# The chunked scan of a hybrid decoder layer: y turned by DMA, w_out scaled by ScalarE, decayed x made from PSUM

### What is the reference?

```python
# Mamba-2 group, in chunks of 128 tokens
chunk_states = einsum('bcsgn,bcsgep->bcgepn', bm, xdt * decay_out[..., None])   # decayed x
y = (y_diag + y_off) + xh * d_skip
y = y.reshape(b_, l_, 1024) * silu(z)
y_ssm = group_rms_norm(y, ssm_norm_w, 2)
out = einsum('blk,kd->bld', concatenate([y_conv, y_ssm], -1), w_out)            # 2048 -> 1024
```

### What does the change do?

- `yT` and `a_ym_of` go. SyncE issues one transposing DMA of 128x1024 bf16 a chunk (`turn_y`), from a normalized y in two buffers `yn[n % 2]`, between the two loads of `segR`; the second buffer lies in a tensor that is idle then.
- The decayed x is made from the transposed x in PSUM bank 0 instead of its SBUF copy, into two buffers, and ahead of `taps(b)` instead of at the chunk's end. Bank 0 then waits for the copy of x and for the decayed x.
- `scale_wo` moves from VectorE (one instruction a tile) to ScalarE (eight of 128x128 a tile), at other places in the order. The w_out tiles 1 and 2 swap their places in SBUF and are loaded as the conditioning tiles come free.
- The first group of each projection piece waits for the transposes of its four chunks; the load of x piece 2 waits for the last two transposes.

```diff
-                elif c < 3:
+                else:
                     pe.wait_ge(a_xt, c)
-                else:
-                    pe.wait_ge(a_ym, c - 2)
+                    pe.wait_ge(v_xw, c)
...
-            def yT(n):
-                pe.wait_ge(a_yn, 2 * n + 2)
-                pe.wait_ge(*((a_xt, n + 3) if n <= 13 else (a_ym, n)))
-                for kx in range(8):
-                    last = pe.transpose(out=pbb[0][:, kx * 128:(kx + 1) * 128], in_=yn[:, kx * 128:(kx + 1) * 128], identity=identb[:])
-                last.then_inc(p_yT, 1)
...
                 if p == 0:
-                    pe.wait_ge(v_wo, kd + 1)
+                    pe.wait_ge(a_wo, kd + 1)
+                if kd == 0:
+                    pe.wait_ge(*yt_in(4 * p + 2))
+                    pe.wait_ge(*yt_in(4 * p + 3))
...
             def a_sqn_of(n, g):
-                if n >= 1 and g == 0:
-                    act.wait_ge(p_yT, n)
+                if n >= 2 and g == 0:
+                    act.wait_ge(*yt_in(n - 2))
...
+            def scale_wo(kd):                      # ScalarE
+                act.wait_ge(d_f[3 + kd], 16)
+                for k in range(8):
+                    w = wo[kd][:, (8 + k) * 128:(9 + k) * 128]
+                    last = A(w, w, AF.Copy, scale=vecs[:, V_SNWCH + k:V_SNWCH + k + 1])
+                last.then_inc(a_wo, 1)
...
-            def a_ym_of(n):
-                act.wait_ge(p_yT, n + 1)
-                A(YSv[:, :, n * 128:(n + 1) * 128], pbb[0].rearrange("p (k t) -> p k t", t=128)).then_inc(a_ym, 1)
...
+                if c == 15:
+                    scale_wo(0)
                 a_sqc_of(b)
 
             a_rsq_of(31)
+            scale_wo(1)
             a_sqn_of(14, 0)
...
             a_yn_of(14, 1)
-            a_ym_of(14)
+            scale_wo(2)
+            scale_wo(3)
...
             a_yn_of(15, 1)
-            a_ym_of(15)
+            scale_wo(4)
...
+            scale_wo(7)
...
                     conv_out(a - 1)                # VectorE
+                dve.wait_ge(a_xt, c + 1)
+                if c >= 2:
+                    dve.wait_ge(p_st, 2 * c - 2)
+                tt(heads(xw[c % 2]), heads(pbb[0]), bc(wst[:, c * 16:(c + 1) * 16].unsqueeze(2), [128, 16, 64]), ALU.mult).then_inc(v_xw, 1)
                 taps(b)
...
                 conv_out(a)
-                dve.wait_ge(a_xt, c + 1)
-                if c >= 1:
-                    dve.wait_ge(p_st, 2 * m + 2)
-                tt(heads(xw), heads(xTb[c % 2]), bc(wst[:, c * 16:(c + 1) * 16].unsqueeze(2), [128, 16, 64]), ALU.mult).then_inc(v_xw, 1)
...
+            def turn_y(n):                         # SyncE
+                sp.wait_ge(a_yn, 2 * n + 2)
+                sp.dma_start(out=YSv[:, :, n * 128:(n + 1) * 128], in_=yn[n % 2], transpose=True).then_inc(d_yt[n % 2], 16)
...
                     load_segR(c + 1, 0)
+                if c >= 2:
+                    turn_y(c - 2)
+                if c < 15:
                     load_segR(c + 1, 1)
...
-            sp.wait_ge(p_yT, 16)
+            turn_y(15)
+            sp.wait_ge(*yt_in(14))
+            sp.wait_ge(*yt_in(15))
             go(Xt[2].rearrange("p k t -> p (k t)"), x_d[2], d_xin[2])
```

More of the change, by code:

```diff
@@ L166, in build_program @@
         d_wub = [sem(f"d_wub{i}") for i in range(3)]
+        d_yt = [sem(f"d_yt{i}") for i in range(2)]
+        yt_in = lambda n: (d_yt[n % 2], 16 * (n // 2 + 1))
         d_vec, u_pl = sem("d_vec"), sem("u_pl")
@@ L184, in build_program @@
         v_smp, a_smp, p_smp = sem("v_smp"), sem("a_smp"), sem("p_smp")
[L185 to L190, removed]
+        p_g, p_h, p_b, p_q, p_po, p_cbt, p_ad, p_sg, p_xT, p_y, p_st = (
+            sem(n) for n in ("p_g", "p_h", "p_b", "p_q", "p_po", "p_cbt", "p_ad", "p_sg", "p_xT", "p_y", "p_st"))
+        a_gcs, a_bt, a_cbs, a_cB, a_exp, a_rsc, a_sqn, a_rs, a_xt, a_sqc, a_sbf = (
+            sem(n) for n in ("a_gcs", "a_bt", "a_cbs", "a_cB", "a_exp", "a_rsc", "a_sqn", "a_rs", "a_xt", "a_sqc", "a_sbf"))
+        v_tA, v_pf, v_cA, v_mod, v_gb, a_yn, v_out, v_ya, v_sa, v_xw, a_wo = (
+            sem(n) for n in ("v_tA", "v_pf", "v_cA", "v_mod", "v_gb", "a_yn", "v_out", "v_ya", "v_sa", "v_xw", "a_wo"))
         l_g, l_m, l_dec, l_ncp = (sem(n) for n in ("l_g", "l_m", "l_dec", "l_ncp"))
@@ L233, in build_program @@
         segL = [wb(17424 + i * 64, 128) for i in range(2)]
-        xw = wb(9232, 1024)
+        xw = [wb(9232, 1024), snw.bitcast(BF16)[:, 0:1024]]
         Mh = [wb(9744 + i * 512, 1024) for i in range(3)]
@@ L238, in build_program @@
         zs = [wf(14352 + i * 512, 512) for i in range(3)]
-        yn = wb(15888, 1024)
+        yn = [wb(15888, 1024), snw.bitcast(BF16)[:, 1024:2048]]
         CBs = [wf(7940, 256), wf(17168, 256)]
@@ L276, in build_program @@
         sqt = r3(U[:, 10240:14336], 512)
-        wo = [RG[:, 0:2048], RG[:, 6144:8192], RG[:, 8192:10240]] + [U[:, i * 2048:(i + 1) * 2048] for i in range(5)]
+        wo = [RG[:, 0:2048], RG[:, 8192:10240], RG[:, 6144:8192]] + [U[:, i * 2048:(i + 1) * 2048] for i in range(5)]
         first3 = [RG[:, 2048:4096], RG[:, 4096:6144], U[:, 14336:16384]]
@@ L493, in st @@
                     pe.wait_ge(v_sa, 2 * m + 1)
-                mm(pe, pb[2], [(Btok[m % 2][:, g * 128:(g + 1) * 128], xw[:, g * 512:(g + 1) * 512])]).then_inc(p_st, 1)
+                mm(pe, pb[2], [(Btok[m % 2][:, g * 128:(g + 1) * 128], xw[m % 2][:, g * 512:(g + 1) * 512])]).then_inc(p_st, 1)
             def cbt(c):
@@ L571, in pe_program @@
                 seg(c, 3)
-                if c >= 2:
-                    yT(c - 2)
                 if c >= 1:
@@ L601, in pe_program @@
             st(15, 1)
-            yT(14)
             for kd in range(3, 6):
                 o_main(0, kd)
-            yT(15)
             o_main(0, 6)
@@ L613, in ln_mean @@
                 pe.wait_ge(l_acc, 7 * p + 7)
-                pe.wait_ge(*((v_ce, 8 * p) if p else (a_ym, 16)))
+                pe.wait_ge(*((v_ce, 8 * p) if p else (v_xw, 16)))
                 mm(pe, pb[0], [(ones, lsum)]).then_inc(p_mu, 1)
@@ L922, in a_sqn_of @@
             def a_sqn_of(n, g):
-                if n >= 1 and g == 0:
-                    act.wait_ge(p_yT, n)
+                if n >= 2 and g == 0:
+                    act.wait_ge(*yt_in(n - 2))
                 act.wait_ge(l_g, 2 * n + g + 1)
-                A(yn[:, g * 512:(g + 1) * 512], tA[n % 2][:, g * 512:(g + 1) * 512], AF.Square, accum_out=small[:, g:g + 1]).then_inc(a_sqn, 1)
+                A(yn[n % 2][:, g * 512:(g + 1) * 512], tA[n % 2][:, g * 512:(g + 1) * 512], AF.Square, accum_out=small[:, g:g + 1]).then_inc(a_sqn, 1)
             def a_rs_of(n):
@@ L934, in a_rs_of @@
                 A(small[:, 2:4], small[:, 2:4], AF.Exp, scale=-0.5).then_inc(a_rs, 1)
+            def scale_wo(kd):
[4 more added lines that the diff above has]
+                last.then_inc(a_wo, 1)
             def a_yn_of(n, g):
                 act.wait_ge(a_rs, 2 * n + 2)
-                A(yn[:, g * 512:(g + 1) * 512], tA[n % 2][:, g * 512:(g + 1) * 512], AF.Identity, scale=small[:, 2 + g:3 + g]).then_inc(a_yn, 1)
-            def a_ym_of(n):
-                act.wait_ge(p_yT, n + 1)
-                A(YSv[:, :, n * 128:(n + 1) * 128], pbb[0].rearrange("p (k t) -> p k t", t=128)).then_inc(a_ym, 1)
+                A(yn[n % 2][:, g * 512:(g + 1) * 512], tA[n % 2][:, g * 512:(g + 1) * 512], AF.Identity, scale=small[:, 2 + g:3 + g]).then_inc(a_yn, 1)
             for c in range(16):
@@ L980, in act_program @@
                 a_exp_of(c, 3)
-                if c >= 2:
-                    a_ym_of(c - 2)
                 a_rsq_of(a)
@@ L1003, in act_program @@
             a_yn_of(15, 1)
-            a_ym_of(15)
+            scale_wo(4)
+            scale_wo(5)
+            scale_wo(6)
+            scale_wo(7)
             act.wait_ge(p_smp, 1)
@@ L1312, in conv_out @@
                 stt(crow(k, t0, t0 + 512), gb[s % 2], vecs[:, V_CNW + k:V_CNW + k + 1], pb[7], ALU.mult, ALU.mult).then_inc(v_out, 1)
[L1314 to L1317, removed]
             def mod_of(c):
@@ L1351, in dve_program @@
                 conv_out(a)
-                dve.wait_ge(a_xt, c + 1)
-                if c >= 1:
-                    dve.wait_ge(p_st, 2 * m + 2)
-                tt(heads(xw), heads(xTb[c % 2]), bc(wst[:, c * 16:(c + 1) * 16].unsqueeze(2), [128, 16, 64]), ALU.mult).then_inc(v_xw, 1)
-            scale_wo(0)
             off_part(15, 0)
@@ L1360, in dve_program @@
             off_part(15, 1)
-            scale_wo(1)
             y_add(15, 0)
             s_add(15, 0)
-            scale_wo(2)
             y_add(15, 1)
             s_add(15, 1)
-            scale_wo(3)
             dve.wait_ge(v_mod, 16)
@@ L1391, in dve_program @@
             tt(sgb, sbb, scv, ALU.mult).then_inc(v_smp, 1)
-            scale_wo(4)
-            scale_wo(5)
             dve.wait_ge(a_smp, 1)
@@ L1400, in res1 @@
                 X = Xt[p][:, kd, :]
-                if g in (1, 2):
```

(9 more changed lines are left out.)

### What does the profiler show before the change?

The page is one execution under the profiler, slowest core; times in us unless marked ns, Lnnn a source line. Parts: engine busy times, 40 slices in busy tenths (PEclk is TensorE's granted clock), DMA queues, the critical chain, the costliest instruction groups (busy, mean ns, idle before and its releaser), DMA issues.

```text
span 1120.9 us, 21108 instructions; the slowest of 8 cores (1116.4 to 1120.9 us)
## 1 busy us (share of the span) xinstructions
PE 1011.2 (90%) x6664; PEld 535.1 (48%) x6664; DVE 693.8 (62%) x1201; ACT 513.2 (46%) x882; POOL 479.1 (43%) x432
## 2 busy tenths in 40 slices
PE   1389999999999999768999999999999999999992
PEld 1135454454455445424443446555555555554571
DVE  0176955588888887835789754454445444445774
ACT  0176976668778879812333552013201320123454
POOL 2152110167678667714367641444444440012432
PEclk9999999999999999979999999999999999999996
DMA  9997343337665645455773094365566542200113
GB/s 142 241 227 112 110 102 102 98 77 122 126 124 102 125 85 106 83 182 168 211 209 102 4 151 90 83 123 122 125 121 129 120 88 39 39 4 0 76 76 150
DMA packets 95467, 125.95 MB, mean 112 GB/s; under 512 B 11440, under 2 KB 73008, under 8 KB 93696
## 3 DMA queue, kind: packets, MB, share of 16 engines
q0 software_dynamic: 19792, 49.82, 27.5%
q1 hardware_dynamic: 75568, 74.78, 23.0%
HBM read 143.63 MB, written 31.03 MB: 156 GB/s over the span
## 4 chain that ended last, share of the span: by engine, by line
PE 69%; issue 7%; DMA 7%; ACT 6%; DVE 6%; SPq 3%; POOL 1%; ACTq 0%; DVEq 0%; POOLq 0%
PE PS L60 64%; ACT s_W L741 4%; SPq L1788 3%; DVE s_W L1129 3%; DMA s_RG<-w_xbc 2%; DMA s_YS<-x 1%; DMA s_RG<-w_ada 1%; DVE s_W L1121 1%; DMA s_YS<-sts 1%; PE PS L528 1%; DVE s_RG L1121 1%; DMA s_W<-sts 1%; ACT s_U L741 1%; PE PS L702 1%; PE PS L483 1%
## 5 line engine op out<-in xcount | busy, mean ns | idle before, releaser
L60 PE MATMUL PS<-s_U,s_RG 128*128 128x512 bf16 (+1 forms) x1424 | 272.6, 338 | 5.6 <-DVE s_U L1126 3.9
L741 ACT ACTIVATE s_W<-PS 128x512 f32<-128x512 f32 (+5 forms) x288 | 165.1, 611 | 124.5 <-PE PS L60 119.8
L1569 POOL TENSOR_TENSOR s_W<-s_W 128x512 bf16<-128x512 f32 (+2 forms) x112 | 162.3, 1471 | 109.3 <-ACT s_W L741 83.4
L60 PE MATMUL PS<-s_YC,s_U 128*128 128x512 bf16 (+3 forms) x911 | 190.7, 345 | 6.9 <-ACT s_W L741 4.0
L1129 DVE SCALAR_TENSOR_TENSOR s_W<-PS,s_mod,s_W 128x512 f32<-128x512 f32 (+3 forms) x192 | 125.1, 659 | 112.7 <-PE PS L60 109.2
L1129 DVE SCALAR_TENSOR_TENSOR s_W<-s_W,s_vecs 128x1024 f32<-128x1024 f32 (+1 forms) x136 | 144.4, 1065 | 66.0 <-ACT s_W L741 57.7
L60 PEld LDWEIGHTS PS<-s_U,s_RG 128*128 128x128 bf16 x1424 | 114.9, 98 | 125.7 <-issue 9.9
L60 PE MATMUL PS<-s_YS,s_U 128*128 128x512 bf16 (+3 forms) x872 | 155.8, 334 | 1.8 <-DVE s_YS L1121 1.8
L741 ACT ACTIVATE s_BC<-PS 128x512 f32<-128x512 f32 (+3 forms) x81 | 41.2, 509 | 228.7 <-PE PS L60 224.4
L60 PE MATMUL PS<-s_YS,s_RG 128*128 128x512 bf16 (+3 forms) x792 | 139.5, 333 | 0.0
L1121 DVE TENSOR_TENSOR s_W<-PS,s_W 128x512 f32<-128x512 f32 (+1 forms) x161 | 103.4, 682 | 39.4 <-PE PS L60 28.6
(11 more groups left out here) (189 smaller groups left out, 1172.9 us busy)
## 6 DMA issues: line engine op xcount, KB each, us to landing
s_RG<-w_ada POOLq DMA_DIRECT2D x24, 512.0 KB, 10.6
s_W<-x SPq DMA_DIRECT2D x5, 2048.0 KB, 11.1
zd<-s_W SPq DMA_DIRECT2D x32, 256.0 KB, 2.1
s_W<-zd SPq DMA_DIRECT2D x32, 256.0 KB, 7.2
s_RG<-w_cv POOLq DMA_DIRECT2D x24, 256.0 KB, 11.1
s_YS<-sts SPq DMA_DIRECT2D x12, 512.0 KB, 6.9
yT<-s_W SPq DMA_DIRECT2D x3, 2048.0 KB, 7.0
s_RG<-sts SPq DMA_DIRECT2D x11, 512.0 KB, 6.6
```

The costliest lines, as they stand in the source:

```text
L60: last = pe.matmul(out, lhsT=l, rhs=m, start=(i == 0), stop=(i == len(pairs) - 1))
L741: A = lambda out, in_, func=AF.Copy, **kw: act.activation(out=out, in_=in_, func=func, **kw)
L1569: return pool.tensor_tensor(out=out, in0=in0, in1=in1, op=op)
```

### How long did it take before?

| | before |
|---|---|
| median of 3 runs (lowest to highest) | 1122.56 us (1121.58 to 1128.64) |
| profiled execution, its own time | 1122.47 us |
| span of the profiled core | 1120.9 us |
| granted TensorE clock, mean over the span | 0.972 to 0.979 on the eight cores |
| TensorE busy | 1011.2 us (90%) |
| VectorE busy | 693.8 us (62%) |
| ScalarE busy | 513.2 us (46%) |
| GpSimd busy | 479.1 us (43%) |

### Did it help?

The edit saved 1.1% of the run time.

| | before | after |
|---|---|---|
| median (lowest to highest), 4 runs each | 1123.85 us (1121.58 to 1128.64) | 1111.41 us (1108.82 to 1115.05) |
| ratio to before, 95% interval | | 0.989 (0.9864 to 0.9915) |
| profiled execution, its own time | 1122.47 us | 1108.82 us |
| span of the profiled core | 1120.9 us | 1107.3 us |
| spans of the eight cores | 1116.4 to 1120.9 us | 1093.0 to 1107.3 us |

The kernel is 12.4 us faster, 1.1%. The last row says more: the fastest cores gained some 24 us, and they drifted 14 us apart.

A forecast was written before the change was run, and what follows sets the result against it. TensorE was taken to bound the 16-chunk loop and the start of the output projection; 9 us from w_out scaling plus 6.3 from transposes made 15.3 us, so 1107 us, range 1093 to 1129.

The forecast's parts named there:

- stays one VectorE instruction of the same size: Loop: decayed x, same size, moves ahead of the taps; may delay them about 1.2 us, TensorE has slack; nothing counted.
- Eight transposes a chunk, 6.3 us of TensorE: Loop: the DMA takes over eight transposes a chunk, 0.45 us of TensorE, for 14 chunks 6.3 us won.
- The strongest way to slower: Loop: operand behind each transposing DMA lands late, TensorE waits 2 to 3 us in 15 chunks, 38 us lost, 1145 us.
- Nine us behind the loop: Start of output projection: scaling w_out on ScalarE wins 9 us, half of TensorE's 19.7 us of waits rounded down.
- The long scaling of 6.37 us on VectorE: Loop's end: first w_out scaling takes 6.37 us; ScalarE's 2 to 2.5 a tile, matmuls start near 475 instead of 480.

### Why was the prediction right in its sum and wrong in two of its terms?

I forecast 1107 us (1093 to 1129) and faster; measured were 1111.41 us, 12.4 us less against 15.3 counted. The main cause of the gain is one that I had at zero: the decayed x is made early, and from PSUM. Built up part by part, the kernel took 1.0021 of the time of before with only the scaling of w_out moved to ScalarE, 0.9909 with the decayed x moved as well, and 0.989 with the transposing DMA on top (the last two lie within each other's intervals). The DMA's own gain was given back on the slowest core, because a small load waited behind each chunk's transposing DMA: there (core 2) the loop became only 2.9 us shorter, from 254.2 to 251.3, and what lies behind the loop 8.7 us.

That the sum came out near is in part luck: 10 to 13 us of loop that I hadn't counted stand against some 14 us lost on the slowest core behind the transposing DMA, which I had named as a risk and left out of the sum.

- **The decayed x "stays one VectorE instruction of the same size", no gain counted: this step failed.** I took the duration for fixed. In the kernel before, its 15 instances in the loop averaged 2.85 us, from 1.22 to 5.68, the long ones where it began while an instruction of GpSimd was under way; with one operand in PSUM all took 1.22, beside GpSimd too. With TensorE's transposes in place of the DMA, undoing that part alone (x again from SBUF, at the chunk's end, one buffer) lengthened the loop from 244.1 to 257.0 us. The runs undo source, place and buffer together, so how the 12.9 us divide among them is not shown. The Trainium skill, SBUF — State Buffer, section "Who interferes with whom", says that a VectorE instruction with both inputs in SBUF contends with a GpSimd instruction that reads SBUF, and that one with at most one SBUF input outside the two-port modes doesn't; the trace agrees, 5.68 against 1.22 us.
- **Eight transposes a chunk, 6.3 us of TensorE: right.** With TensorE's transposes the loop took 244.1 us, with none 237.4, so 6.7 us. But none of it reached the slowest core.
- **The strongest way to slower, the operand behind the transposing DMA lands late: right as a mechanism, its size too large.** I had put 2 to 3 us in each of 15 chunks; the profiled core waited 9.3 us in five waits, the others 0.9 to 7.1 us. With the matmuls that then ran slower (the eight behind the longest wait took 3.60 us where such eight take 1.89; the granted clock of that 28 us stretch was 0.88, between the two levels of 1.2 and 2.4 GHz) core 2's loop took 251.3 us instead of 237.4. Without the transposing DMA the kernel took 0.9775 of the time of before, with it 0.989. With the transpose issued one place later, behind that load, the loop was 237.3 to 239.1 us on all eight cores.
- **Nine us behind the loop, as half of TensorE's four waits for w_out: near in size in the whole change, but not by what I named.** On cores 0, 4 and 7 the gap between the loop and the projection fell by 5.2 to 5.3 us, its first piece changed by -1.6 to +0.6, and all that follows fell by 2.2 to 2.4, which no run here explains: 7 to 9 us in all, 6 to 9 over the eight cores. ScalarE's scaling took 2.43 us a tile, as counted, and the gap fell from 11.7 to 6.5 us. But the waits didn't halve: on the profiled core they were 5.13, 2.88 and 7.93 us, 15.9 together against 19.7. And alone the scaling wins nothing: with only w_out moved to ScalarE the kernel took 1.0021 of the time of before. The first piece grew there from about 48 to 53 us, with a wait of 7.4 us behind the norm of the last chunk, as in the whole change, and one more of 3.6 us behind its copy. The term needs the transposing DMA, which takes that copy off ScalarE.
- **The long scaling of 6.37 us on VectorE** that I read as its cost looks like the same thing: in the kernel before it ran from 473.49 to 479.86 us, over three GpSimd instructions from 474.40 to 478.77, ended 1.09 us behind the last of them, and the later scalings took 1.22 to 2.04 us. It began ahead of the three, while GpSimd issued DMAs, so who was first doesn't explain it.

What stays open: the time of the whole kernel with the transpose behind the load, of which only six cores at full clock are known (1088.7 to 1093.9 us); how much of the decayed x's 12.9 us is its source and how much its place; and why the loads lag more on some cores than on others.

### What carries over to other kernels?

Look at lowest and highest of an instruction's durations, not only at its mean or its median: an elementwise instruction that takes 1.2 or 5.7 us by what a neighbour engine does is a lever, and an operand that is in PSUM anyway may take it out of the way. A DMA that frees TensorE isn't free on its queue: put the small load that an engine will wait for ahead of the large one (here that shortened the loop on every core; the time of the whole kernel with it is not shown). And judge a kernel of several cores by the spread of their spans too, since late loads on one core can decide the time.

### What did the runs show of the hardware that I had not expected?

- VectorE's 128x1024 bf16 product of two SBUF operands took 1.22 us when it began ahead of an instruction of GpSimd, which then took 2.95 us instead of 1.91. When it began while one was under way, it took up to 5.68 us, and in five of eight such cases ended 1.09 us behind the whole run of five (6.82 us), not behind the one that was under way. With one operand in PSUM: 1.22 us, each of sixteen times.
- A transposing DMA of 128x1024 bf16 from SBUF to SBUF took 1.2 to 1.8 us of the issuing queue on core 2, a plain one of the same bytes 0.60; both landed after 3 to 18 us, median 7.7 and 8.6. Issued by ScalarE it stopped that engine for 1.8 us a chunk and made the kernel 0.7% slower.
- A load of 6 KB issued 1.7 us behind a transposing DMA, with the weight loads of GpSimd under way, released its matmul 16.9 us later.
